# Token indices ahead of the gates, weight loads after the first gather, and a scatter that adds rows per token

**Trace summary.** How to read it: one execution, slowest core, us unless ns; L and a number is a source line. 1 busy time by engine, 2 the same in 40 slices (tenths; PEclk the granted TensorE clock), 3 DMA queues, 4 the chain that set the end, 5 groups by cost and what they waited for, 6 DMA issues and landing times.

```text
span 1596.6 us, 22269 instructions
## 1 busy us (share of the span) xinstructions
PE 1505.1 (94%) x6803; PEld 1181.0 (74%) x6804; DVE 1404.0 (88%) x1188; ACT 1023.9 (64%) x835; POOL 225.9 (14%) x133
## 2 busy tenths in 40 slices
PE   1899988769999999999999999999999999999997
PEld 1455577657888888888888888888888888888873
DVE  4398767669999999999999999999999999999996
ACT  1113654237777777777777777777777777777772
POOL 1000653000111111111111111111111111111110
PEclk9798979779999999999999999999999999999999
DMA  9932431666899985788888889889999994888865
GB/s 335 415 141 87 170 119 50 240 264 247 368 371 373 374 369 228 310 344 342 369 370 365 372 369 371 366 335 381 373 373 382 375 379 182 331 358 367 361 225 231
DMA packets 80053, 494.24 MB, mean 310 GB/s; under 512 B 13715, under 2 KB 14455, under 8 KB 26173
## 3 DMA queue, kind: packets, MB, share of 16 engines
q1 hardware_dynamic: 48908, 331.15, 50.7%
q10 hardware_dynamic: 19008, 138.42, 21.7%
q0 software_dynamic: 12112, 24.37, 4.4%
HBM read 489.15 MB, written 25.44 MB: 322 GB/s over the span
## 4 chain that ended last, share of the span: by engine, by line
PE 86%; DVE 8%; DMA 4%; issue 1%; SPq 1%; ACT 1%; DVEq 0%; ACTq 0%; POOLq 0%
PE ps L1583 31%; PE ps L1609 23%; PE ps L1586 16%; DMA w_slots<-in_w_mod 3%; DVE arena L870 2%; PE ps L1577 2%; PE ps L1566 2%; PE ps L1444 2%; PE ps L1322 2%; PE ps L1559 2%; PE ps L1325 1%; PE ps L1655 1%; DVE arena L829 1%; PE ps L1358 1%; PE ps L1378 1%
## 5 line engine op out<-in xcount | busy, mean ns | idle before, releaser
L719 ACT ACTIVATE w_ring<-w_slots 128x2048 fp32r<-128x2048 f32 x272 | 518.0, 1917 | 235.1 <-PE ps L1586 141.6
L1133 DVE TENSOR_TENSOR w_ring<-w_slots,w_ring 128x2048 fp32r<-128x2048 f32 x272 | 616.8, 2289 | 34.4 <-ACT w_ring L719 30.1
L1583 PE MATMUL ps<-w_ring,xT 128*128 128x512 f32 x2176 | 555.9, 398 | 0.0
L1583 PEld LDWEIGHTS ps<-w_ring,xT 128*128 128x128 f32 x2176 | 406.4, 189 | 85.3 <-issue 0.6
L1609 PE MATMUL ps<-w_ring,aT 128*128 128x512 f32 x1632 | 379.1, 392 | 0.0
L1609 PEld LDWEIGHTS ps<-w_ring,aT 128*128 128x128 f32 x1632 | 304.0, 188 | 61.6
L1139 DVE TENSOR_TENSOR w_ring<-w_slots,w_ring 128x2048 fp32r<-128x2048 f32 x136 | 308.2, 2287 | 24.7 <-ACT w_ring L723 24.7
L1586 PE MATMUL ps<-w_ring,xT 128*128 128x512 f32 x1088 | 292.5, 391 | 0.0
L723 ACT ACTIVATE w_ring<-w_slots 128x2048 fp32r<-128x2048 f32 x136 | 257.3, 1924 | 53.7 <-PE ps L1586 53.7
L1586 PEld LDWEIGHTS ps<-w_ring,xT 128*128 128x128 f32 x1088 | 204.9, 188 | 43.7
L490 POOL DMA_INDIRECT ys_scratch<-arena,cur_out x33 | 71.2, 2158 | 815.4 <-ACT arena L714 815.4
(11 more groups left out here) (271 smaller groups left out, 1153.7 us busy)
## 6 DMA issues: line engine op xcount, KB each, us to landing
w_slots<-in_exp_w SPq DMA_DIRECT2D x260, 1024.0 KB, 9.9
w_slots<-in_exp_w ACTq DMA_DIRECT2D x132, 1024.0 KB, 7.9
w_slots<-in_w_mod SPq DMA_DIRECT2D x16, 1024.0 KB, 18.7
w_slots<-in_w_in SPq DMA_DIRECT2D x8, 1024.0 KB, 20.9
w_slots<-in_w_mod SPq DMA_DIRECT2D x16, 512.0 KB, 5.2
w_slots<-ys_scratch SPq DMA_DIRECT2D x4, 2048.0 KB, 12.1
w_slots<-in_w_out SPq DMA_DIRECT2D x4, 1024.0 KB, 4.8
arena<-in_x SPq DMA_DIRECT2D x1, 2048.0 KB, 14.4
```

The lines of the kernel that those rows point to most:

```text
L719: nc.scalar.activation(w_ring[:, (k + off) % NRING, HI, :], w1_slots[:, k, :], ACT.Copy).then_inc(h_w1, 1)
L1133: V.tensor_tensor(w_ring[:, r, LO, :], w1_slots[:, k, :], w_ring[:, r, HI, :].bitcast(F32), ALU.subtract).then_inc(d_w1, 1)
L1583: T.matmul(ps[:, n, :], xT[:, x, k, :], w_ring[:, r, HI, 512 * n:512 * n + 512], start=False, stop=False)
```

**Old kernel.**

| what | us |
|---|---|
| time, median of 3 runs (lowest, highest) | 1597.8 (1597.51, 1599.4) |
| the profiled execution: its own time | 1598.45 |
| the profiled execution: its span in the trace | 1596.6 |
| TensorE busy | 1505.1 (94% of the span) |
| VectorE busy / ScalarE busy / GpSimd busy | 1404.0 / 1023.9 / 225.9 |
| one pass of the expert loop, by the chain of waits (439.36 to 475.07) | 35.7 |
| busy share of the DMA engines in that pass | 0.89 |
| loop: scatter begins on GpSimd / gather begins on GpSimd | 442.63 / 450.85 |
| loop: gather, median from issue to landing | 9.8 |
| end of the last down projection (L1609) | 1560.95 |

**Task.**

```python
def moe_ffn(h, router_w, router_b, w1, b1, w2, b2):
    logits = (hf @ router_w + router_b)                  # 512 x 32
    top_vals, top_idx = lax.top_k(logits, 4)
    gates = jax.nn.softmax(top_vals, axis=-1)
    # the 2048 (token, expert) pairs are sorted by expert and padded to blocks of 128 rows of one expert
    def expert_block(xb, e):                             # xb: 128 gathered rows of h
        hh = xb @ w1[e] + b1[e]                          # 1024 -> 2048
        return clamped_swiglu(hh) @ w2[e] + b2[e]        # 1024 -> 1024
    y_assign = ys[dest] * g_sorted[:, None]              # each row times its gate
    return segment_sum(y_assign, tok_sorted, 512)        # the four rows of each token are added

x = x + gate2 * moe_ffn(h, ...)
return _rmsnorm(x, final_norm_g)
```

**Modification.** Four things are done. (1) `memb` and the matrices that count it are bf16; the per-token part of the table is made in `route`; the token numbers of the first block are fetched with a small product of their own (`first_tokens`), and the first gather is issued on them, before the gates are normalised. The rest of `block_experts` moves into the first block's step. (2) The queue that loads the first expert's second weights waits for the first gather. (3) The output buffer has one row per token and 128 spare rows; it is zeroed early with five DMAs, and the scatter adds to it. Slots without a token add to a spare row, `min(token, 512 + p)`. (4) At the end one row per token is read back in place of four.

```diff
+            nc.gpsimd.memset(zeros, 0.0).then_inc(g_zero, 1)
+            pool.wait_ge(s["p_proj"], 5)
+            for t in range(NT + 1):
+                pool.dma_start(ys_d[part(t), :].rearrange("p (c q) -> p c q", q=P),
+                               zeros[:, None, :].to_broadcast([P, KC, P])).then_inc(st_zero, 16)
...
             for c in range(4):   # sync engine: second weights of the first expert
+            sp.wait_ge(b_gat, 16)     (ahead of this loop)
                 sp.dma_start(w2_slots[:, c, :], w2_r[e_first, c]).then_inc(l_w2[c], 16)
...
             def scatter(g):
                 pool.indirect_dma_start(ys_d, bass.IndirectOffsetOnAxis(ap=cur_out[:], axis=0), y_sb, None,
-                                        bounds_check=S * TOPK - 1, oob_is_err=False).then_inc(b_sca, 16)
+                                        bounds_check=S + P - 1, oob_is_err=True, compute_op=ALU.add).then_inc(b_sca, 16)
...
             # route(t)
-                V.tensor_reduce(memb[:, t, :], eq4[:, t, :, :], AX.X, ALU.add).then_inc(s["v_memb"], 1)
+                V.tensor_reduce(memb[:, t, :], eq4[:, t, :, :], AX.X, ALU.max).then_inc(s["v_memb"], 1)
-                link(V.tensor_tensor(tmp4[:, t, :, :], eq4[:, t, :, :], asg[:, t, None, :].to_broadcast(every), ALU.mult))
-                link(V.tensor_reduce(tab_r[:, t, :], tmp4[:, t, :, :], AX.X, ALU.add))
-                V.scalar_tensor_tensor(tab_r[:, t, :], memb[:, t, :], -float(EMPTY), tab_r[:, t, :], ALU.mult, ALU.add)
+                link(V.tensor_copy(vtab[:, t, :, 0], stage[:, 0, t, :]))
+                V.tensor_tensor(vtab[:, t, :, 1], stage[:, 0, t, :], vtab[:, t, :, 0], ALU.subtract).then_inc(s["v_chain"], 1)
...
             # VectorE after pos
+            one_hot(0)
+            dve.wait_ge(b_tok, 1)
+            link(V.tensor_reduce(st[:, 151:152], ps[:, 4, 0:2], AX.X, ALU.add))
+            V.tensor_scalar(cur_tok[:], st[:, 151:152], float(EMPTY), None, ALU.add).then_inc(b_first, 1)
             (then a_gexp, gsum, gk, eq4, tab_g and three gate columns of vtab, as before)
...
+                    if k == 5 and not tail:
+                        link(block_experts(FIRST_BLKS, FIRST_BLKS + 20))
+                        block_experts(FIRST_BLKS + 20, MAXBLK).then_inc(s["v_blocks"], 1)
...
             # VectorE before the first block
-            one_hot(0)
-            link(block_experts(FIRST_BLKS, FIRST_BLKS + 20))
-            table(0)
             select(selA, 0, b_selA)
-            dve.wait_ge(s["g_first"], 1)
-            block_experts(FIRST_BLKS + 20, MAXBLK).then_inc(s["v_blocks"], 1)
-            for k in range(2):
-                low_w1(0, k, off=1)
             low_x(0)
-            low_w1(0, 2, off=1)
+            low_w1(0, 0, off=1)
+            table(0, first=True)
+            for k in range(1, NRING):
+                low_w1(0, k, off=1)
...
             # VectorE at the end, per tile of 128 tokens
-                link(V.tensor_tensor(y, y, ps[:, 2 * t:2 * t + 2, :].rearrange("p b n -> p (b n)"), ALU.add))
-                link(V.tensor_tensor(y, y, fin_gate2, ALU.mult))
-                V.tensor_tensor(fin_x1[:, t, :], fin_x1[:, t, :], y, ALU.add).then_inc(f_sum, 1)
+                link(V.tensor_tensor(fin_y[t], ps[:, 2 * t:2 * t + 2, :].rearrange("p b n -> p (b n)"), fin_gate2, ALU.mult))
+                V.tensor_tensor(fin_x1[:, t, :], fin_x1[:, t, :], fin_y[t], ALU.add).then_inc(f_sum, 1)
...
             # TensorE: counting
-                last = T.matmul(ps[:, 2, 0:NE], ones, memb[:, t, :], start=(t == 0), stop=(t == NT - 1))
+                last = T.matmul(ps[:, 2, 0:NE], ones_b[:], memb[:, t, :], start=(t == 0), stop=(t == NT - 1))
...
             # TensorE: the end, per tile; tiles 0 and 1 now have their base rows ahead of the wait for the last block
-                for r in (2, 3):
-                    for h in range(2):
-                        T.matmul(ps[:, 2 * t + h, :], ident, y[:, r, 512 * h:512 * h + 512], start=False, stop=False)
+                for h in range(2):
+                    T.matmul(ps[:, 2 * t + h, :], ident, fin_y[t][:, 512 * h:512 * h + 512], start=False, stop=False)
```

More of the change, by code:

```diff
@@ L53 @@
 C_TOK = C_IOE + NE
-C_ASG = C_TOK + NT
-C_RW = C_ASG + NT * TOPK
+C_DUM = C_TOK + NT
+C_RW = C_DUM + 1
 C_RC = C_RW + 2
@@ L78, in constants @@
     c[:, C_TOK:C_TOK + NT] = tok - EMPTY
-    c[:, C_ASG:C_ASG + NT * TOPK] = (tok[:, :, None] * TOPK + np.arange(TOPK)).reshape(P, -1)
+    c[:, C_DUM] = S + p
     for ch in range(2):
@@ L189, in build @@
         fin_sq = w1_slots[:, 3, 0:D]
+        zeros = arena[:, 13376:13376 + P]
         ident_b = sb("ident_b", [P, P], BF16)
@@ L193, in build @@
         hotT = view(36, S).rearrange("p (t q) -> p t q", t=NT)
-        fin_y = [(w1_slots[:, 4:6, :], w1_slots[:, 6:8, :], w2_slots[:, 0:2, :], w2_slots[:, 2:4, :])[t] for t in range(NT)]
+        fin_y = [w1_slots[:, 4 + t // 2, D * (t % 2):D * (t % 2) + D] for t in range(NT)]
         routing = view(34, 1024)
         lg = routing[:, 0:NT * NE].rearrange("p (t e) -> p t e", t=NT)
-        memb = routing[:, 128:256].rearrange("p (t e) -> p t e", t=NT)
+        memb = routing[:, 128:192].bitcast(BF16).rearrange("p (t e) -> p t e", t=NT)
         pos = view(63, 128).rearrange("p (t e) -> p t e", t=NT)
         eq4 = sb("eq4", [P, NT, NE, TOPK])
-        tmp4 = view(46, NT * NE * TOPK).rearrange("p (t e k) -> p t e k", t=NT, e=NE)
         nblk4 = view(46, NE * NT).rearrange("p (e b) -> p e b", e=NE)
@@ L208, in build @@
         i8f = routing[:, 704:736].rearrange("p (t k) -> p t k", t=NT)
-        gk = routing[:, 736:752].rearrange("p (t k) -> p t k", t=NT)
-        gsum = routing[:, 752:756]
+        gk = routing[:, 192:208].rearrange("p (t k) -> p t k", t=NT)
+        gsum = routing[:, 208:212]
         cnt = routing[:, 768:800]
@@ L215, in build @@
         slot_no = arena[:, 63 * 256 + 128:64 * 256]
-        vtab = view(55, NT * NE * 4).bitcast(BF16).rearrange("p (t e c) -> p t e c", t=NT, c=8)
+        vtab = view(55, NT * NE * 3).bitcast(BF16).rearrange("p (t e c) -> p t e c", t=NT, c=6)
         hot_b = view(52, NT * P // 2).bitcast(BF16).rearrange("p (t s) -> p t s", t=NT)
-        stage = routing[:, 256:640].rearrange("p (c t e) -> p c t e", c=3, t=NT)
+        stage = routing[:, 256:512].rearrange("p (c t e) -> p c t e", c=2, t=NT)
+        ones_b = sb("ones_b", [P, P], BF16)
+        tri_b = sb("tri_b", [P, P], BF16)
         egf = sb("egf", [P, MAXBLK])
@@ L261, in build @@
         q_w1, q_w2, g_xg, b_yfree = (sem(n) for n in ("q_w1", "q_w2", "g_xg", "b_yfree"))
-        st_x1, st_g2 = sem("st_x1"), sem("st_g2")
+        st_x1, st_g2, st_zero, g_zero = sem("st_x1"), sem("st_g2"), sem("st_zero"), sem("g_zero")
+        b_tok, b_first = sem("b_tok"), sem("b_first")
         (b_hot, b_tab, b_idx, b_gat, b_xps, b_xH, b_xL, b_sig, b_hread, b_act, b_aps, b_aH, b_aL, b_yev, b_sca,
-         b_selA, b_sum, b_chain, b_cur, b_one, b_issued) = (sem("b_" + n) for n in (
+         b_selA, b_sum, b_chain, b_one, b_issued) = (sem("b_" + n) for n in (
              "hot", "tab", "idx", "gat", "xps", "xH", "xL", "sig", "hread", "act", "aps", "aH", "aL", "yev",
-             "sca", "selA", "sum", "chain", "cur", "one", "issued"))
-        f_ld, f_pair, f_g3, f_gturn, f_gT, f_sum, f_sq, f_sd, f_o, f_zero, f_hot, f_turn, f_hotT, f_y, f_last, f_clear, f_base = (sem("f_" + n) for n in (
-            "ld", "pair", "g3", "gturn", "gT", "sum", "sq", "sd", "o", "zero", "hot", "turn", "hotT", "y", "last", "clear", "base"))
+             "sca", "selA", "sum", "chain", "one", "issued"))
+        f_ld, f_g3, f_gturn, f_gT, f_sum, f_sq, f_sd, f_o, f_hot, f_turn, f_hotT, f_y, f_last = (sem("f_" + n) for n in (
+            "ld", "g3", "gturn", "gT", "sum", "sq", "sd", "o", "hot", "turn", "hotT", "y", "last"))
         x_rows = a["x"].rearrange("b (t p) d -> p (b t) d", p=P)
@@ L348, in _ @@
                 sp.dma_start(h2_d[part(t), :], rows[:, t, :]).then_inc(st_h2, 16)
-            for t in range(NT):
                 sp.dma_start(x1_d[part(t), :], x1[:, t, :]).then_inc(st_x1, 16)
@@ L355, in _ @@
             e_first = sp.value_load(egi[0:1, 0:1], min_val=0, max_val=NE - 1)
+            sp.wait_ge(b_gat, 16)
             for c in range(4):
@@ L385, in _ @@
             for t in range(NT):
[L386 to L389, removed]
+                sp.dma_start(fin_y[t], ys_d[part(t), :]).then_inc(l_fin[t], 16)
             for t in range(NT):
@@ L477, in gather @@
             def gather(g, first=False):
-                pool.wait_ge(b_idx, g + 1)
+                if first:
+                    pool.wait_ge(b_first, 1)
+                else:
+                    pool.wait_ge(b_idx, g + 1)
                 pool.sem_inc(b_issued, 1)
@@ L516, in _ @@
                 step(g)
[L518 to L527, removed]
             scatter(prev_b)
@@ L554, in _ @@
             own_root(st[:, 4:8], st[:, 0:4], D, NT)
```

(104 more changed lines are left out.)

19 lines of the change are left out of this document (7 added, 12 removed).

**After the run.** Run time went down by 1.3%.

| | before | changed |
|---|---|---|
| median of 4 runs, us (lowest, highest) | 1598.07 (1597.51, 1599.4) | 1578.15 (1576.38, 1579.3) |
| the profiled execution: time, us | 1598.45 | 1576.38 |
| the profiled execution: span, us | 1596.6 | 1574.6 |
| TensorE busy / VectorE busy, us | 1505.1 / 1404.0 | 1492.0 / 1391.4 |
| bytes moved on the queue of GpSimd's DMAs, MB | 24.37 | 35.89 |

The ratio is 0.9873 (95% interval 0.9856 to 0.989): 19.9 us less by the medians. The changed kernel's profiled execution was its fastest, so the two spans differ by 22.0 us.

A forecast was written before the change was run, and what follows sets the result against it. TensorE was taken to bound the expert loop (35.7 us a pass), its work unchanged, so the gain comes from the ends: 1597.8 - 12 (front) - 8 (end) = 1578 us. Predicted 1579 us, range 1569 to 1606.

The forecast's parts named there:

- The counting products: Front: VectorE's 3.0 us wait for the counting products goes, with bf16 and a shorter `route`.
- Indices ahead of the gates: Front: compare and two-column product first, about 2.7 us, indices at about 317 us; 3.6 us of gate work during the fetch.
- The fetch: Front: rows fetched and turned after indices at about 317 us; low part of x ready near 325.5 us.
- the 10 us that it booked for early indices: Front: indices at about 317 us, not 325.5, make the low part of x ready near 325.5: 10 us gained.
- The terms of the front: Front: early indices gain 10 us, block tables take back 1 us, the 3.0 us counting wait goes: about 12 us.
- Block tables in the first block: First block: VectorE, nearly as busy as TensorE there, gets 4 us of block tables; 1 us is taken back.
- The end: End: half the read-back matmuls go, 6.9 us, and the last tile's 1.23 us addition: about 8 us.
- The loop: Expert loop: the scatter of 128 rows, reading before writing, is absorbed; under 2 us to spare, DMA engines 0.89 busy.
- its slower side: Loop: scatter some 4 us later holds the gather; TensorE stalls 1.5 us in some 32 passes: 1626 us; slower, chance 0.21.

**Why the prediction was right, and what it left out.**

It forecast 1579 us (range 1569 to 1606) from a sum of 1578 us; 1578.15 us was measured, and 1598.07 us before. The change took 19.9 us by the medians. The main cause is the front: the indices of the first gather stood 8.6 us after the router's last product (302.56 to 311.12 us) in place of 20.3 us (305.27 to 325.56 us), the gather on them still landed after 3.5 us because the weight loads were held back for it, and the stretch from the router's end to the first block's first product fell from 30.15 to 17.54 us. The second is the end: from the end of the last down projection to the end of the span, 35.65 us became 27.88 us, as half of the products that add the read-back rows are gone. The expert loop gave and took nothing: a pass took 35.69 us before and after.

- **The counting products.** The prediction said that the 3.0 us for which VectorE waited for the float32 counts would go. With the counts alone put back to float32 the front stretch was 3.4 us longer (20.90 us), and the kernel took 1582.45 us. Right.
- **Indices ahead of the gates.** It said that the token numbers would stand 2.7 us after `pos` (the slot numbers), and that the gates would be hidden behind the fetch. In the trace the numbers stood at 311.12 us, 3.0 us after `pos` (308.11 us). With the gates alone put first the front stretch was 3.2 us longer and the kernel took 1581.07 us. Right in kind; the gates' price was put at 3.6 us.
- **The fetch, where a step was missing.** It let 8.5 us pass from the token numbers to the low part of x (what is left of the gathered rows after their high part is taken), and the trace has 8.84 us (311.12 to 319.96 us). But this took for granted a first gather about as quick as before (3.3 us to landing), and the prediction never spoke of the hold, the line that makes the loads of the first expert's second weights wait for the first gather. Before the change the gather was issued at 325.6 us, when those 4 MB were nearly in; issued at 311 us, it meets them. With the hold alone taken out, the first gather landed after 8.5 us in place of 3.5 us, the front stretch was 4.9 us longer, and the kernel took 1582.48 us. So 5 of the 10 us that it booked for early indices are there only because of a line that it did not price. The Trainium skill, "DMA: Bandwidth & Descriptors", section "Queues, rings and completion order", says that each DMA engine takes turns between the queues that have work, a packet at a time. By that rule a gather under weight loads gets only a share of each engine, and the traces agree (3.5 us without those loads, 8.5 us under them).
- **The terms of the front don't add.** With the gates and the first 20 block tables put back ahead of the first gather, the other 20 right behind it, no hold, and float32 counts, the front stretch was 27.32 us, 9.8 us more, while hold (4.9), gates (3.2) and counts (3.4) make 11.5 us one by one, without the block tables. In that kernel the gather was issued at 320.07 us and landed after 4.5 us without any hold, near 325.4 us, and VectorE was busy with tables and weights until 329.3 us, so its landing was hidden. Of the remaining 2.8 us to the kernel before, 2.05 us are two lines of VectorE that wrote the destination and token columns after the gates, where the changed kernel has token columns alone, written earlier; the prediction did not book them apart, and no run takes the rest apart.
- **Block tables in the first block.** It allowed 1 us; TensorE waited 0.7 us for them, and the first block took 0.7 us more. Right.
- **The end.** It said 6.9 us for half of the read-back products and 1.23 us for an addition on the last tile. The products gave 6.87 us (25.83 to 18.96 us), the part behind them 0.90 us (9.82 to 8.92 us). With each read-back row added twice, and so the number of these products as before, the stretch was 25.82 us again, though only 2 MB were read back: the products set it, and not the bytes. Right.
- **The loop.** It said that a scatter of all 128 rows that reads before it writes would be absorbed. The scatter landed after 11.9 us in place of 10.1 us, the gather after 9.7 us (9.8 us before), and TensorE's stretch stayed (1214.51, then 1214.06 us). Right, but its reason, DMA engines that were 0.89 busy, did not show it: the trace has the scatter 1.8 us later, not the 4 us of its slower side, and the gather no later at all. That side is near: with each scatter issued twice the gather landed after 12.5 us, TensorE waited 22.5 us for it in 26 passes, and the kernel took 1611.94 us, 1% above the kernel before. Whether the gather then stood behind the scatters on their queue, as the prediction's slower side has it, or shared the DMA engines with more traffic, no run shows.

What the forecast could not know: the profiled execution of the changed kernel had 2.7 us less ahead of the router's end (one group of 24 output products took 5.74 us against 7.34 us), and 1.5 us more in the last down projection, at a granted clock of 0.88 against 1.00. Over the changed kernel and its six variants the router's end lies between 302.56 and 305.51 us, and it was 305.27 us before, so the 2.7 us is no effect of the change that could be shown. That the forecast's sum met the median within 0.2 us is partly luck, as such differences are larger than that and the sum has no term for them.

**What to carry to other kernels.**

When a small transfer on the chain is moved earlier, look at what is on the DMA engines at its new time: here half of what early indices gave (5 of 10 us) hung on holding back 4 MB of loads that nobody needed yet. Here an addition done by a DMA replaced products and read-backs at the end at no cost to the loop. Such a swap is safe as long as the next transfer in line still lands ahead of its reader; read that margin (here 1.7 us: gather landed near 444.8 us, rows turned at 446.5 us) and not the DMA engines' mean share. Undoing the parts of the front one by one overstated what three of them give together (11.5 us against 9.8 us), so undo parts together as well.

**What the hardware showed that was not expected.**

- A scatter that adds float32 rows in DRAM landed only 1.8 us later than the plain one that it replaced (11.9 against 10.1 us), though it moved all 128 rows and not the filled ones alone, and GpSimd took 2.77 us for it against 2.2 us.
- With the DMA engines 0.89 busy in a pass before, the heavier scatter cost nothing (over the loop their busy share went from 0.85 to 0.91), and a second one of the same size cost 1.0 us in a pass of 35.7 us.
- After a wait of TensorE of 2.7 to 2.8 us, the same 48 matmuls took 11.02 us in the kernel before and in one variant, and 12.10 to 12.60 us in the changed kernel and the other five variants. The granted clock over the stretch was 1.00 in the two short ones and 0.88 in the changed kernel. As one kernel with the change has 11.02 us too, the 1.5 us is not shown to be an effect of the change; with a single profile of the kernel before, it is not ruled out either.
